# A decoder step on one core: decode samples and slot assignment moved into the output-projection stage

**Profile.** How to read it: one execution, slowest core, us unless ns; L and a number is a source line. 1 busy time by engine, 2 the same in 40 slices (tenths; PEclk the granted TensorE clock), 3 DMA queues, 4 the chain that set the end, 5 groups by cost and what they waited for, 6 DMA issues and landing times. The chain is left out here.

```text
span 3459.7 us, 48542 instructions
## 1 busy us (share of the span) xinstructions
PE 2988.9 (86%) x17843; PEld 1563.4 (45%) x17843; DVE 2040.2 (59%) x3834; ACT 907.7 (26%) x1769; POOL 327.4 (9%) x314
## 2 busy tenths in 40 slices
PE   8999999999999967999157998099999999999970
PEld 3555544555554436878113444044444444444430
DVE  4666566666666644655435665266666666666658
ACT  2222232222232224545002333012222222222212
POOL 0111111111111100000110000400000000000013
PEclk9999999999999988999578999599999999999995
DMA  8122111222112136443744442389999999999968
GB/s 298 52 102 77 70 70 70 86 102 91 70 70 70 64 88 155 130 127 99 196 139 142 138 137 89 135 344 410 414 415 415 414 411 412 412 412 411 410 271 363
DMA packets 205641, 724.75 MB, mean 209 GB/s; under 512 B 68456, under 2 KB 107112, under 8 KB 179960
## 3 DMA queue, kind: packets, MB, share of 16 engines
q1 hardware_dynamic: 178240, 638.92, 48.9%
q0 software_dynamic: 17280, 59.34, 4.8%
q10 hardware_dynamic: 10048, 25.57, 2.1%
HBM read 619.32 MB, written 171.57 MB: 229 GB/s over the span
## 5 line engine op out<-in xcount | busy, mean ns | idle before, releaser
L361 PE MATMUL z_ps<-w_in,xT 128*128 128x512 f32 x1904 | 859.5, 606 | 5.6 <-DMA w_in<-in_w_in_dram 5.4
L361 PEld LDWEIGHTS z_ps<-w_in,xT 128*128 128x128 f32 x1904 | 361.9, 195 | 423.0 <-issue 418.7
L1897 PE MATMUL a_ps<-w_gate,xT 128*64 128x512 f32 x1024 | 456.0, 598 | 3.4 <-DVE hidden L1985 2.8
L1897 PE MATMUL a_ps<-w_up,xT 128*64 128x512 f32 x1024 | 456.0, 598 | 0.0
L1897 PEld LDWEIGHTS a_ps<-w_gate,xT 128*64 128x64 f32 x1024 | 135.6, 137 | 287.4 <-issue 286.4
L1969 DVE COPY hiddenT<-h_ps 128x384 f32<-128x384 f32 x64 | 35.7, 557 | 387.1 <-PE h_ps L1915 387.1
L1414 PE MATMUL o_ps<-w_out,catT 128*128 128x512 f32 x544 | 245.3, 610 | 1.9 <-issue 1.0
L615 DVE TENSOR_TENSOR masked<-p_ps,pair_masks 128x1024 f32<-128x1024 f32 x64 | 78.3, 1224 | 271.0 <-PE p_ps L325 271.0
L530 POOL TENSOR_TENSOR kd<-decay,kT 128x896 f32<-128x896 f32 x64 | 133.0, 2079 | 1090.0 <-ACT decay L446 1090.0
L1925 PE MATMUL ya_ps<-w_down,hiddenT 128*64 128x512 f32 x1024 | 233.8, 598 | 1.3 <-ACT y L1854 1.3
L1906 PE MATMUL b_ps<-w_gate,xT 128*32 128x256 f32 x2048 | 233.4, 380 | 0.0
(11 more groups left out here) (302 smaller groups left out, 4215.2 us busy)
## 6 DMA issues: line engine op xcount, KB each, us to landing
w_gate<-in_w_expert_gate_dram SPq DMA_DIRECT2D x64, 2048.0 KB, 10.1
w_up<-in_w_expert_up_dram SPq DMA_DIRECT2D x64, 2048.0 KB, 17.0
w_down<-in_w_expert_down_dram SPq DMA_DIRECT2D x64, 2048.0 KB
scratch_y_slots<-y ACTq DMA_DIRECT2D x64, 384.0 KB, 10.5
scratch_y_slots<-blank POOLq DMA_DIRECT2D x6, 2688.0 KB, 14.8
w_in<-in_w_in_dram SPq DMA_DIRECT2D x7, 2048.0 KB, 13.0
scratch_att<-att_rows SPq DMA_DIRECT2D x48, 264.0 KB, 2.2
parts<-scratch_att SPq DMA_DIRECT2D x16, 792.0 KB, 6.4
```

Source lines behind the costliest of these rows:

```text
L361: last = nc.tensor.matmul(z_ps[(u + g) % 2][:], xT[:, u, t, :], w_in[:, t, Z_COLUMN[g]:Z_COLUMN[g] + 512], start=(t == 0), stop=(t == KT - 1))
L1897: last = nc.tensor.matmul(a_ps[k * WIDE:(k + 1) * WIDE, :], xT[:, u, c, 0:WIDE], w[:, u, c, :], start=(c == 0), stop=(c == KT - 1))
```

**Old kernel.**

| what | value |
|---|---|
| median of 3 runs | 3468.43 us (3467.27 to 3471.91) |
| profiled execution | 3461.48 us, span of the core 3459.7 us |
| TensorE busy | 2988.9 us (86%) |
| VectorE busy | 2040.2 us (59%) |
| ScalarE busy | 907.7 us (26%) |
| GpSimd busy | 327.4 us (9%) |
| DMA | 724.75 MB, mean 209 GB/s |

**Task.**

```
h    = rmsnorm(x);  z = h @ w_in
o_hg = gated linear recurrence of 4 heads (f, i, q, gate from z)
o_at = 8 heads, three dilated windows (128,1), (512,4), (2048,16), merged by their softmax denominators
x1   = x + concat(o_hg, o_at) @ w_out
h2   = rmsnorm(x1)
group = top-1 of 8, experts = top-2 of the 8 in the group, gates from both softmaxes
y    = x1 + sum over the two experts of gate * (silu(h2 @ w_g) * (h2 @ w_u)) @ w_d
out  = rmsnorm(y)
```

**Modification.** Stages 3 and 5 are gone. Their work stands inside stage 4, which is now written out tile by tile for `n` from 0 to 19 (17 tiles and three rounds for what follows the last).

- The output weights and constants are loaded by SP in the attention stage, behind the store of unit 15 (27 transfers, `load_out_weights`). The attention's `qT` and `kT` lie in the buffers of the expert weights `W["gate"]` and `W["up"]`.
- Samples: GpSimd issues the loads, updates the state and now multiplies the keys by the query (three products of 128x4096, by turns in two buffers); VectorE only sums them, in rounds 3, 4 and 6; TensorE weighs the values in rounds 10 and 12, four samples side by side in four groups of 32 output partitions. The 17th tile's input is ready at the end of VectorE's round 15.
- Order of a round: the rows of tile `n-1` are turned between the two halves of the projection of tile `n`, the merge runs two tiles ahead, and the routing stands ahead of the refinement of the root.
- Slots: each tile's ranks are computed two rounds after it, and one-hot products add its token numbers to a table; no scatter, no table in DRAM. The final slot numbers are computed by VectorE in the expert stage. Token numbers of late blocks (65 and up) come from 34 small bf16 products in the expert stage.
- The first two experts' gate and up weights are loaded in rounds 13 and 14, the down weights when the expert stage starts.

```diff
-    prompt_attention(nc, A, S)
-    sample_mixer(nc, A, S)
-        project_out_and_route(nc, A, S, R)
-            assign_slots(nc, A, S, R, W)
+                prompt_attention(nc, A, S, O, R, W)
+                project_out_and_route(nc, A, S, O, R, W)
             experts(nc, A, S, R, W)
@@ prompt_attention, SP
                 store(k)
+                if k == 15:
+                    load_out_weights(sp, A, O, R, out_loaded)
@@ project_out_and_route, GpSimd (new)
+            nc.gpsimd.tensor_tensor(state, state, per_column(2), ALU.mult).then_inc(state_steps, 1)
+            pool.wait_ge(wide_in, 16)
+            nc.gpsimd.tensor_tensor(v, v, per_column(1), ALU.mult).then_inc(state_steps, 1)
+            pool.wait_ge(state_steps, 2)
+            nc.gpsimd.tensor_tensor(state, state, v, ALU.add).then_inc(state_done, 1)
+            pool.wait_ge(state_done, 1)
+            pool.dma_start(A["new_hgrn_sample"].rearrange("b h k v -> k b h v"), state).then_inc(state_stored, 16)
+            pool.dma_start(ring[1], window(A["cache_attn_k"], DILATIONS[1])).then_inc(keys_in[1], 16)
+            for p in range(3):
+                pool.wait_ge(keys_in[p], 16)
+                nc.gpsimd.tensor_tensor(ring[p % 2], ring[p % 2], aq_wide, ALU.mult).then_inc(products, 1)
+                if p == 1:
+                    pool.wait_ge(score_ready, 1)
+                    pool.dma_start(ring[0], window(A["cache_attn_k"], DILATIONS[2])).then_inc(keys_in[2], 16)
@@ project_out_and_route, TensorE
+            for n in range(NT + 3):
+                if n < NT:
+                    project(n, 0)
+                if 1 <= n <= NT:
+                    turn_rows(n - 1)
+                if n >= 3:
+                    fill_table(n - 3)
+                if 2 <= n <= NT + 1:
+                    rank(n - 2)
+                if n + 1 < TILES:
+                    turn_att(n + 1)
+                if n < NT:
+                    project(n, 1)
+                if 1 <= n <= NT:
+                    take_logits(n - 1)
+...
@@ project_out_and_route, VectorE
+            for n in range(NT + 3):
+                if n < NT:
+                    add_input(n, 0)
+                if 1 <= n <= NT:
+                    drains(n - 1)
+                if n >= 3:
+                    add_table(n - 3)
+                if 2 <= n <= NT + 1:
+                    place(n - 2)
+                if n + 1 < TILES:
+                    put_att(n + 1)
+                if n + 2 < TILES:
+                    merge(n + 2)
+                if n < NT:
+                    add_input(n, 1)
+                if n + 2 < TILES:
+                    merge_end(n + 2)
+...
+                if 1 <= n <= NT:
+                    routing(n - 1)
+                if n < NT:
+                    dve.wait_ge(guessed, n + 1)
+                    if n:
+                        dve.wait_ge(h2_ready, n)
+                    refine_rsqrt(nc, dve, rstd[:], guess[:], mean[:], tmp[:], steps, 3 * n, rstd_ready)
+                if 1 <= n <= NT:
+                    routing_end(n - 1)
+                sample_piece(n)
@@ experts, VectorE
+            finish_slots()
+            body(0, 0, 0, 0)
+            find_late_blocks()
+            body(1, 1, 0, 1)
+            number_late_blocks()
+            body(2, 0, 1, 2)
+            place_late_rows()
@@ experts, TensorE, behind block 60
+            pe.wait_ge(late_ready, 3)
+            for i in range(HITS):
+                last = nc.tensor.matmul(late_ps[0:CAP, 0:2 * MORE_BLOCKS], at_late_row[:, i, :],
+                                        late_numbers[:, i].rearrange("p a b -> p (a b)"), start=(i == 0), stop=(i == HITS - 1))
```

More of the change, by code:

```diff
@@ new lines, in project_out_and_route @@
+        at_rank = sb("at_rank", [P, 2, CAP], BF16)
+        numbers = sb("numbers", [P, 2, 2, EXPERTS], BF16)
+        table = sb("table", [P, CAP])
+        count, count_i = sb("count", [P, EXPERTS]), sb("count_i", [P, EXPERTS], I32)
+        blocks, through, ones, passed = (sb(n, [P, EXPERTS]) for n in ("blocks", "through", "ones5", "passed"))
+        expert_of = sb("expert_of", [P, 1])
+        rows = sb("s_rows", [NS, 4, 512])
+        SLOT = {SQ: 0, SK: 1, SF: 2, SG: 3}
+        ring = [W["gate"][:, i].rearrange("p t n -> p (t n)").rearrange("p (b n) -> p b n", b=NS) for i in range(2)]
@@ L1324, in project_out_and_route @@
         route = sem("route_steps4")
[L1325 to L1332 removed]
+        taken_ready, ranked, rank_steps, numbers_ready, tabled, table_added = (
+            sem(n + "4") for n in ("taken_ready", "ranked", "rank_steps", "numbers_ready", "tabled", "table_added"))
@@ L1698, in _ @@
+            done = [0]
+            def chain(instruction):
+                done[0] += 1
+                instruction.then_inc(tail, 1)
+                dve.wait_ge(tail, done[0])
             dve.wait_ge(counted, 1)
-            chain(nc.vector.tensor_scalar(count[:], count_ps[:], -1.0, 0.0, ALU.add, ALU.max))
+            chain(nc.vector.tensor_scalar(count[:], count_ps, -1.0, 0.0, ALU.add, ALU.max))
             chain(nc.vector.tensor_copy(count_i[:], count[:]))
@@ new lines, in finish_slots @@
+            def finish_slots():
+                chain(nc.vector.tensor_tensor(shift[:], R["chosen"][:], R["first"][:].unsqueeze(1).unsqueeze(1).broadcast_to([P, NT, 2, EXPERTS]),
+                                              ALU.mult))
+                chain(nc.vector.reduce_sum(moved[:], shift[:], axis=AX.X))
+                chain(nc.vector.tensor_tensor(moved[:], moved[:], R["expert"][:], ALU.subtract))
+                chain(nc.vector.tensor_scalar(moved[:], moved[:], float(CAP), float(CAP * (EXPERTS - 1)), ALU.mult, ALU.add))
+                chain(nc.vector.tensor_scalar(beyond[:], R["rank"][:], float(CAP), None, ALU.is_ge))
+                chain(nc.vector.tensor_tensor(moved[:], moved[:], beyond[:], ALU.mult))
+                chain(nc.vector.scalar_tensor_tensor(slot_f[:], R["expert"][:], float(CAP), R["rank"][:], ALU.mult, ALU.add))
+                chain(nc.vector.tensor_tensor(slot_f[:], slot_f[:], moved[:], ALU.add))
+                chain(nc.vector.tensor_copy(R["slots"][:], slot_f[:].rearrange("p n k -> p k n")))
```

1033 lines of the change are left out of this document (528 added, 505 removed).

**Outcome.** Change in run time: -4.5%.

The changed kernel takes 3312.4 us (median of 4 runs, 3310.1 to 3314.0), the kernel before 3467.9 us (4 runs, 3464.5 to 3471.9): a ratio of 0.9551 with a 95% interval of 0.9539 to 0.9562. That is 155.5 us gained where the prediction had 142 from the profiled execution. The profiled execution of the changed kernel has a span of 3312.1 us against 3459.7, a difference of 147.6. The other 8 us are an offset that I had carried over: the median of before lies above its profiled execution, that of the changed kernel does not (its profiled execution took 3313.95).

The account below looks back on a forecast made before the run. TensorE was taken to bound the expert stage and nearly the output stage, with holes between. Terms summed to -142 us from the profiled 3461.5, giving 3319.5; a 7.0 us median offset made 3326 us, range 3281 to 3370.

Parts of the forecast that it names:

- attention, later end: Attention stage: 27 added loads delay a store whose buffer VectorE needs; 12 us lost, bounds 0 and 20.
- samples' stage: Between attention and the output stage: the separate samples' stage, 1661.57 to 1802.91, goes; 141.3 us gained.
- start-up: Output stage's start, from weight issue to first product: 30.7 us becomes 12.3; 18.4 us gained.
- sixteen rounds by themselves: Output stage: new order leaves rounds at 18.4 us, gain 0, 8 either way; T is the second projection half's end.
- samples' own work, with the 17th tile: Output stage: samples' products, values, sums, small rest and the 17th tile add 25 us, bounds 15 and 46.
- GpSimd beside VectorE: Output stage, rounds 1 to 4: six GpSimd instructions make two-input VectorE instructions stand; 38 us lost, bounds 0 and 49.
- tail: From the last projection's end to the expert stage: 29.5 us instead of 90.6; 61.1 us gained.
- expert start: Expert stage's start-up without the gain's loads: 9 us instead of 10.4; 1.4 us gained.
- the port costs nothing: Rival, output stage: VectorE slips its work between, or GpSimd's instructions fall in its waits; 3288 us, chance 0.18.
- the full lock: Rival, output stage: every VectorE instruction but PSUM reads stands, GpSimd's loads late too; 3342 us, chance 0.15.
- the bound of the round: Rival, output stage: VectorE bounds the round, each taking 2.5 us more, 40 over 16 rounds; 3366 us, chance 0.13.
- the clock did not stay down: Judges the rival that new waits keep TensorE at half clock, 269 us over 17 rounds; 3595 us, chance 0.02.

Follow-up runs that it names:

- experiment 7: All the samples' own work left out of the changed kernel's output stage, the 17th tile's sample columns set to zero; 3255.9 us, ratio 0.9388 to the kernel before.
- experiment 2: The changed kernel with its six GpSimd products each cut to one column, waits, loads and stores kept; 3281.8 us, ratio 0.9459 to the kernel before.
- Experiment 4: The changed kernel with a tile's rows turned behind both projection halves again, not between them; 3327.7 us, ratio 0.9582 to the kernel before.
- experiment 1: The changed kernel with each of the six GpSimd products issued as eight of 128x512; 3310.4 us, ratio 0.9538 to the kernel before.
- experiment 5: The changed kernel with the first two w_down loads issued only once the first gather has landed; 3304.1 us, ratio 0.9522 to the kernel before.
- experiment 9: The changed kernel with all six products over 128x4096 on VectorE, none on GpSimd; 3295.5 us, ratio 0.9499 to the kernel before.

**Why the prediction was right, step by step.**

The forecast was 3326 us; the direction and most of the mechanism held. That the time came within 14 us is in part luck: the order of the rounds gave 12.6 us that I had at nothing, the offset of the median was 8.6 too high, and the other terms, together 7 too low, took a part of that back. Term by term, from the profiled execution, in us:

| term | forecast | measured | from |
|---|---|---|---|
| attention, later end | +12 | +15.4 | 1661.57 to 1676.92 |
| samples' stage | -141.3 | -141.3 | |
| start-up | -18.4 | -18.2 | 12.5 after 30.7 |
| sixteen rounds by themselves | 0 | -12.6 | experiment 7 |
| samples' own work, with the 17th tile | +25 | +27.6 | below |
| GpSimd beside VectorE | +38 | +36.6 | experiment 2, gross |
| clock and first loads | +3 | in the others | |
| tail | -61.1 | -62.3 | 28.3 after 90.6 |
| expert start | -1.4 | +3.7 | 14.1 after 10.4 |
| experts, late products | +2.2 | +3.5 | 1216.2 after 1212.7 |
| sum | -142 | -147.6 | spans |

- **What is removed** was read off rightly: start-up, stage and tail are within 1.2 us each. What goes is a stretch between two rows and needs no model; what stays of the start-up and the tail was added up from parts (those of the tail give 29.1, where I wrote 29.5).
- **"The new order gains nothing by itself"** failed; this is the largest term that made the forecast too high. I let the chain through routing end at T + 9.7 and the wait for rows be 1.0. The chain ends at T + 9.4, the wait is 0.62, and a round is 17.85. Experiment 7 gives the whole: from the first projection's start to the last one's end 308.1 us, less the 8.3 of the 17th tile, against 312.4 before. That is 12.6 less, beyond my bound of 8. Experiment 4 shows that it is the order: without it the same rounds take 18.5 to 19.0.
- **GpSimd against VectorE** was right in mechanism and in size (36.5 to 36.6, forecast 38), and in place but for the last product, which came in round 5. The sizes of the three key products were each off by 1.1 to 2.7 us both ways, so that the sum came out as close as it did has some luck in it. The rival "the port costs nothing" would have had rounds 2 and 3 at 18; the rival of the full lock would have had sums and one-element casts stand, and they did not: the merge's sum beside the product of 1737.74 took its usual 1.91 us.

```profile
1737.80 1.91 DVE L1589 TENSOR_REDUCE att<-scaled 128x512 f32<-128x1536 f32 x1
```

  The Trainium skill's section "SBUF: two separate sides" (page "SBUF — State Buffer") counts VectorE's faster one-input forms among those that stand. By this rule, the trace agrees: L1495, with one SBUF source, took 5.87 us and L1539 took 8.61, though the profile does not show which form an instruction ran in. A cast and a scalar instruction of one element ran on. A product of one element with two sources in SBUF stood in experiment 1 (L105, 1.26 us). The prediction's sum had left the one-input instructions out, and they changed which instruction stood, not by much how many microseconds.
- **Samples' own work**: sum nearly right, parts not. The 17th tile cost 8.3, not 5.8; the state products 6.4, not 5.5 (I had read the 9.35 us of before as work at half clock, but the granted clock over that stretch was 0.76, and at 1.00 they now take 7.15); the two groups of values 5.9, not 5 (my 0.114 us a pass should be 0.057, 233.4 over 4096; the 6.9 did not hang on it); the sums cost 6.5 together (rounds 6 and 8 in experiment 2, each the round behind a sum), not 7.2. With 1.6 of small rest that is 28.7; by difference, 364.0 of the stage less 299.8 and 36.6 leaves 27.6.
- **Attention**: VectorE got one new wait for a store, of 13.2 us, and its waits rose by 12.6 in all (43.3 after 30.7), forecast 12. The stage's end moved by 15.4; 9.4 us of spread between runs of the same attention code leave the rest open.
- **Expert start**: I had the down weights need no cover, and looked only at the first down product. They go out 0.2 us ahead of the first gather and slow it: experiment 5, in which the start takes 8.2 us, where I had 9.
- **The median**: the offset of 7.0 us above the profiled execution did not carry over. It made 8.6 us of the 14 by which the forecast lies too high; the terms made the other 5.6.

VectorE did not become the bound of the round, and the clock did not stay down: TensorE's mean granted clock in the stage is 0.93 of full.

**What to carry to other kernels.**

- Work for GpSimd is not free because GpSimd is idle. A product of 4096 columns took it 8.8 us and held VectorE's chain for 5 to 9 of them, where VectorE did it in 4.4. Six such products cost 37 us on GpSimd and some 13 on VectorE. Cutting them up hardly helped here, since VectorE works in small dependent instructions.
- Look one round further for what an extra piece of work costs. A sum of 4.4 us with 2.1 of small work behind it left its own round at 17.85 us, and the next one took 6.4 more.
- When stages are fused, list which transfers now leave in one block and which small transfer is behind them: a store behind the issue of 26 loads and a gather behind 4 MB of weights cost 9 and 6 us here. Spreading the loads over later iterations gave back the one, and issuing the weights one wait later the other.
- When a term is bounded by a chain that ends about when the engine wants its result, work the chain out to the end before it is called zero: 0.5 us a round and the ends of the stage made 12.6 us.

**What the hardware showed.**

A short wait of TensorE can cost more than its length. In round 8 it waited 3.8 us for rows, and what followed ran slower. TensorE's rows there, and the granted clock (the column before the last two) in round 6 without such a wait, then in round 8 for the 3.7 us behind the wait and for the next 7.5:

```profile
1884.86 1.97 PE L1320 MATMUL t_ps<-ident,h 128*128 128x128 f32 x8 [3.76 <-ACT h L1456]
...
1886.91 1.10 PE L1294 MATMUL a_ps<-ident,att 128*128 128x128 f32 x4
1887.80 8.58 PE L1308 MATMUL o_ps<-w_out,catT 128*128 128x512 f32 x16
```

```profile
1845.70:1854.00 8.30, 8.26 (x32) 4.58 (x33) 6.41 (x19) 3.20 (x5) 0.00 (x0) 1.00 0.63 215
1884.80:1888.50 3.70, 3.64 (x17) 3.22 (x18) 2.29 (x8) 0.01 (x1) 0.00 (x0) 0.50 0.72 273
1888.50:1896.00 7.50, 7.50 (x16) 3.29 (x15) 4.01 (x12) 0.22 (x1) 0.00 (x0) 0.84 0.54 186
```

The clock stood at its lower level (0.50, 1.2 GHz) right behind the wait. The turned rows took 1.97 us instead of 1.10, the half projection 8.58 instead of 7.03, and the round was 24.2 instead of 17.85, so that 3.1 us more of waiting than round 6 has cost 6.4. The waits of 0.6 us in undisturbed rounds left the clock at 1.00. Likewise the 17th tile: a wait of 5.9, and 8.3 gained by its removal.

Shorter waits went both ways. In experiment 2, round 6 had a wait of 2.00 us; the granted clock in the 3.9 us behind it was 1.00, and the round took 1.4 more than 17.85, just what the wait was longer than 0.6. In experiment 9, round 3 had a wait of 2.33; the clock in the 3.7 us behind it was 0.61, and the round took 3.4 more, 1.7 of it the longer wait.
